# The forget gate's chain in the first head re-timed, and the transposes of the FoX heads grouped

## What was changed

The forget gate's weights get a semaphore and a load of their own, behind the second x slice and no longer among the constants; they are multiplied by the gain and split in three whole-tile operations and no longer in 32. pe_rows moves from the end of head 0's unit 5 to behind its tile 2, and the two halves of the log-sigmoid and the running sum move five slots up. In head 0 the cached keys and values are loaded ahead of the wait for the running sum, the log forget values are stored behind the decay loads, and only the decay store is waited for. For the first head GpSimd makes the norms' roots before it masks the decay. In SLOTS the three transposes of q and k all stand behind slot 9, those of p0 to p2 behind slot 27, and those of p3, pn and g behind slot 30.

```diff
@@ sp_start, sp_end
+            if u == 1:
+                sp.dma_start(self.wf[:], d["w_f"]).then_inc(self.wf_in.sem, 16)
-        sp.dma_start(self.wf[:], d["w_f"]).then_inc(self.consts.sem, 16)
...
-        self.n_const = 16 * (3 + len(K.loads))
+        self.n_const = 16 * (2 + len(K.loads))
 
     def sp_end(self, sp):
         sp.wait_ge(self.f_neg.sem, 1)
-        sp.dma_start(self.c.dram["decay"], self.nF[:]).then_inc(self.out.sem, 16)
+        sp.dma_start(self.c.dram["decay"], self.nF[:]).then_inc(self.decay_out.sem, 16)
+        sp.wait_ge(self.decay_out.sem, 16)
+
+    def sp_logf(self, sp):
         sp.dma_start(self.c.dram["out_logf"][:, 0:SEQ], self.lf[:, 0:SEQ]).then_inc(self.out.sem, 16)
         sp.dma_start(self.c.dram["out_logf"][:, SEQ:], self.lf[:, SEQ + PAST:]).then_inc(self.out.sem, 16)
-        sp.wait_ge(self.out.sem, 48)
@@ act_forget_weights
-        act_.wait_ge(self.consts.sem, self.n_const)
+        act_.wait_ge(self.wf_g.sem, 1)
         act_.wait_ge(self.zero.sem, 3)
-        for k in range(KT):
-            op = act_.activation(self.wfs[:, k, 0:HEADS], self.wf[:, k, :], ACT.Copy, scale=self.K.g_fox[:, k:k + 1])
-        op.then_inc(self.wf_hi.sem, 1)
+        act_.activation(self.wfs[:, :, 0:HEADS], self.wf[:], ACT.Copy).then_inc(self.wf_hi.sem, 1)
@@ dve_forget_weights
+        gain = self.K.g_fox[:].rearrange("p (k o) -> p k o", o=1).broadcast_to([P, KT, HEADS])
+        dve.wait_ge(self.wf_in.sem, 16)
+        dve.tensor_tensor(self.wf[:], self.wf[:], gain, ALU.mult).then_inc(self.wf_g.sem, 1)
         dve.wait_ge(self.wf_hi.sem, 1)
-        for k in range(KT):
-            op = dve.scalar_tensor_tensor(self.wfs[:, k, 32:48], self.wf[:, k, :], self.K.g_fox[:, k:k + 1],
-                                          self.wfs[:, k, 0:HEADS].bitcast(F32), ALU.mult, ALU.subtract)
-        op.then_inc(self.wf_lo.sem, 1)
+        dve.tensor_tensor(self.wfs[:, :, 32:48], self.wf[:], self.wfs[:, :, 0:HEADS].bitcast(F32),
+                          ALU.subtract).then_inc(self.wf_lo.sem, 1)
@@ FoxHead
     NAMES = ["new_qk", "q", "k", "s3", "s2", "s1", "s0", "sa", "sb", "p0", "p1", "p2", "p3", "pn", "g", "o", "on",
              "ont"]
-    SLOTS = [7, 8, 9, 12, 14, 16, 18, 20, 21, 25, 26, 27, 28, 29, 30, 32, 34, 37]
+    SLOTS = [9, 9, 9, 13, 15, 17, 19, 21, 22, 27, 27, 27, 30, 30, 30, 33, 35, 38]
@@ SyncE, behind the weight loads of a head
+                    sp.dma_start(H.ck[:], d["cache_k"][h]).then_inc(H.ck_in.sem, 16)
+                    sp.dma_start(H.cv[:], d["cache_v"][h]).then_inc(H.cv_in.sem, 16)
+
+                    if g is not None:
+                        H.negmax.wait(sp, g, TT)
                     else:
                         A.sp_end(sp)
-                    sp.dma_start(H.ck[:], d["cache_k"][h]).then_inc(H.ck_in.sem, 16)
-                    sp.dma_start(H.cv[:], d["cache_v"][h]).then_inc(H.cv_in.sem, 16)
-
-                    if g is not None:
-                        H.negmax.wait(sp, g, TT)
...
+                    if g is None:
+                        A.sp_logf(sp)
@@ GpSimd
+                if isinstance(g, int) and g == 0:
+                    H.var.wait(pool, g, 1)
+                    pool.tensor_tensor(H.rstd[:], H.ss[:], H.half[:], ALU.pow).then_inc(H.rst.sem, 1)
                 H.decay_in.wait(pool, g, TT)
...
-                H.var.wait(pool, g, 1)
-                pool.tensor_tensor(H.rstd[:], H.ss[:], H.half[:], ALU.pow).then_inc(H.rst.sem, 1)
+                if not (isinstance(g, int) and g == 0):
+                    H.var.wait(pool, g, 1)
+                    pool.tensor_tensor(H.rstd[:], H.ss[:], H.half[:], ALU.pow).then_inc(H.rst.sem, 1)
@@ ScalarE, head 0
                         if s == 26:
                             A.act_logits(act_)
+                            A.act_soft(act_)
                         if s == 31:
-                            A.act_soft(act_)
@@ VectorE, head 0
                             A.dve_rows(dve)
                             A.dve_logits(dve)
+                            A.dve_soft(dve)
                         if s == 31:
-                            A.dve_soft(dve)
-                        if s == 36:
                             A.dve_scan(dve)
@@ TensorE, head 0
                             if u == 4:
                                 A.pe_sums(pe)
-                            if u == 5:
-                                A.pe_rows(pe)
+                        if g is None and (u, t) == (5, 2):
+                            A.pe_rows(pe)
```

More of the change, by code:

```diff
@@ L320, in __init__ @@
         self.x_hi, self.x_lo, self.squared, self.added = s("a_x_hi"), s("a_x_lo"), s("a_squared"), s("a_added")
-        self.wf_hi, self.wf_lo, self.zero = s("a_wf_hi"), s("a_wf_lo"), s("a_zero")
+        self.wf_in, self.wf_g, self.wf_hi, self.wf_lo = s("a_wf_in"), s("a_wf_g"), s("a_wf_hi"), s("a_wf_lo")
+        self.zero, self.decay_out = s("a_zero"), s("a_decay_out")
         self.f_mm, self.f_mv, self.f_sum = s("a_f_mm"), s("a_f_mv"), s("a_f_sum")
@@ L920, in body @@
                         H.v_lo.wait(sp, g, 1)
-                    else:
-                        A.sp_end(sp)
                     sp.dma_start(H.ck[:], d["cache_k"][h]).then_inc(H.ck_in.sem, 16)
@@ L927, in body @@
                         H.negmax.wait(sp, g, TT)
+                    else:
+                        A.sp_end(sp)
                     row = d["decay"][bass.ds(h, 1)] if not isinstance(h, int) else d["decay"][h:h + 1]
@@ L943, in _ @@
             sp.wait_ge(H.out.sem, HEADS * 4 * 16)
+            sp.wait_ge(A.out.sem, 32)
         @block.gpsimd
```

## The program it belongs to

```python
h = _rms_norm(x, g_norm)
proj = h @ w_in
q, k, v, gate, f_logit = jnp.split(proj, [FOX_WIDTH, 2 * FOX_WIDTH, 3 * FOX_WIDTH, 4 * FOX_WIDTH], axis=-1)
q = _rms_norm(q.reshape(B, T, FOX_HEADS, FOX_HEAD_DIM), g_q)
k = _rms_norm(k.reshape(B, T, FOX_HEADS, FOX_HEAD_DIM), g_k)
logf = jax.nn.log_sigmoid(f_logit.astype(jnp.float32) + b_f.astype(jnp.float32))
F = jnp.cumsum(logf_all, axis=1)
...
logits = jnp.einsum('bqhd,bkhd->bhqk', q, k, preferred_element_type=jnp.float32) * FOX_SCALE
decay = jnp.swapaxes(fq, 1, 2)[..., :, None] - jnp.swapaxes(fk, 1, 2)[..., None, :]
p = jax.nn.softmax(jnp.where(mask, logits + decay, NEG_INF), axis=-1)
o = jnp.einsum('bhqk,bkhd->bqhd', p.astype(v.dtype), v)
o = o.reshape(B, T, FOX_WIDTH) * jax.nn.silu(gate)
return x + o @ w_out, (k, v, logf.astype(x.dtype))
```

## The kernel as it stood

| what | value |
|---|---|
| time, median of 3 runs (lowest to highest) | 2366.46 us (2363.36 to 2369.05) |
| the profiled execution: time, span | 2365.76 us, 2364.0 us |
| TensorE (PE) busy | 2235.4 us, 95% |
| VectorE (DVE), ScalarE (ACT), GpSimd (POOL) busy | 48%, 39%, 9% |
| PE busy in 18.8 to 26.0 us, granted clock | 0.06 us of 7.20, 0.72 |
| granted clock in 26.0 to 30.0 us | 0.65 |
| PE busy in 78 to 110 us, granted clock | 18.97 us of 32.00, 0.80 |
| PE busy in 180 to 247 us and in 247 to 314 us | 66.92 us of 67.00 in each |
| head 0: unit 5 starts, pe_rows starts, unit 6 starts (PE) | 62.42, 68.97, 70.15 us |
| a_F summed, negated and issued for the store (SyncE) | 84.96 us |
| cache_k issued, last of the b_decay loads issued | 87.40, 90.17 us |
| the weights of head 1's unit 2: load issued, used by ACT | 91.13, 100.92 us |
| b_decay_new: median from issue to landing | 9.5 us |
| the jobs of new_qk in two heads in a row start | 169.52, 230.55 us |

### One profiled run, no edit

One profiled execution on the slowest core, in us unless ns is written; L12 is line 12 of the kernel. 1 busy time (PEld: TensorE's weight loads), 2 busy tenths in 40 slices (PEclk: granted clock), 3 DMA queues, 4 the chain that ended last, 5 costly groups with the idle time before them and its releaser, 6 DMA issues. The chain is left out here.

```text
span 2364.0 us, 33512 instructions
## 1 busy us (share of the span) xinstructions
PE 2235.4 (95%) x11777; PEld 1896.9 (80%) x11777; DVE 1142.2 (48%) x2633; ACT 921.4 (39%) x1968; POOL 216.4 (9%) x234
## 2 busy tenths in 40 slices
PE   7799999999999999998997999997699999997998
PEld 5688888888888888877887878887689899986887
DVE  5444444444445544552223433224567777774222
ACT  5344444444444444442223333224345555543111
POOL 0100000000000000100000000004721111110000
PEclk9899999999999999999998999998999999998999
DMA  4233333333333323324323222323321111113331
GB/s 159 86 97 100 96 97 98 103 103 103 98 103 101 97 95 100 115 73 143 120 83 122 82 88 100 101 82 117 119 96 44 58 46 51 49 37 129 120 129 68
DMA packets 106110, 225.21 MB, mean 95 GB/s; under 512 B 10384, under 2 KB 45456, under 8 KB 105920
## 3 DMA queue, kind: packets, MB, share of 16 engines
q1 hardware_dynamic: 106048, 224.35, 29.2%
HBM read 191.42 MB, written 32.89 MB: 95 GB/s over the span
## 5 line engine op out<-in xcount | busy, mean ns | idle before, releaser
L216 PE MATMUL bank<-b_whi,x_hi 128*128 128x512 f32 x1024 | 413.5, 404 | 9.6 <-DVE b_wlo L199 9.6
L216 PE MATMUL bank<-b_whi,x_lo 128*128 128x512 f32 x1024 | 402.5, 393 | 0.0
L216 PE MATMUL bank<-b_wlo,x_hi 128*128 128x512 f32 x1024 | 402.4, 393 | 0.0
L199 DVE SCALAR_TENSOR_TENSOR b_wlo<-b_raw,g_fox,b_whi 128x512 fp32r<-128x512 f32 x256 | 180.8, 747 | 131.2 <-ACT b_whi L186 129.1
L216 PEld LDWEIGHTS bank<-b_whi,x_hi 128*128 128x128 f32 x1024 | 193.6, 189 | 47.0 <-DVE b_wlo L199 9.6
L216 PEld LDWEIGHTS bank<-b_whi,x_lo 128*128 128x128 f32 x1024 | 193.2, 189 | 42.2
L216 PEld LDWEIGHTS bank<-b_wlo,x_hi 128*128 128x128 f32 x1024 | 193.7, 189 | 33.8
L186 ACT ACTIVATE b_whi<-b_raw,g_fox 128x512 fp32r<-128x512 f32 x256 | 170.4, 714 | 78.6 <-PE bank L216 59.5
L216 PE MATMUL bank<-m_whi,x_hi 128*128 128x512 f32 x320 | 124.9, 390 | 0.8 <-DVE m_wlo L199 0.8
L216 PE MATMUL bank<-m_wlo,x_hi 128*128 128x512 f32 x320 | 124.6, 389 | 0.0
L216 PE MATMUL bank<-m_whi,x_lo 128*128 128x512 f32 x320 | 124.5, 389 | 0.0
(11 more groups left out here) (465 smaller groups left out, 5024.0 us busy)
## 6 DMA issues: line engine op xcount, KB each, us to landing
b_raw<-w_fox SPq DMA_DIRECT2D x128, 512.0 KB, 3.5
m_raw<-w_mla SPq DMA_DIRECT2D x40, 512.0 KB, 3.5
c_raw<-w_out SPq DMA_DIRECT2D x32, 512.0 KB, 3.5
g_raw<-w_out SPq DMA_DIRECT2D x32, 512.0 KB, 3.5
f_raw<-w_ukv SPq DMA_DIRECT2D x16, 512.0 KB, 3.5
queries<-e_q SPq DMA_DIRECT2D x16, 480.0 KB, 3.4
f_q<-queries SPq DMA_DIRECT2D x16, 480.0 KB, 3.3
e_raw<-w_uq SPq DMA_DIRECT2D x16, 384.0 KB, 3.3
```

The source lines that it names most:

```text
L199: op = eng.scalar_tensor_tensor(lo[:, k, :], raw[:, k, :], self.gain[:, K:K + 1], hi32[:, k, :], ALU.mult, ALU.subtract)
L216: op = eng.matmul(out, a, w[:, k, :], start=(first and k == 0 and i == 0), stop=(last and k == self.kk - 1 and i == len(pairs) - 1))
```

## Expected

TensorE was taken to bound the layer, standing only twice, in the first 110 us. Gains of 8.5 + 14.1 + 7 = 29.6 us gave 2336.9, predicted as 2337 us, range 2329 to 2348.

## Timing with the edit

Faster: a run takes 1.2% less time than it did.

The changed kernel takes 2336.86 us (median of 4 runs, 2336.07 to 2340.12) against 2367.13 us before: ratio 0.9877, 95% interval 0.9866 to 0.9889, about 30 us less. The profiled execution's span is 2335.0 us against 2364.0.

What follows compares the result with a forecast made beforehand.

Steps and rivals of the forecast that it cites:

- The gate's weights, 8.5 us: First 110 us: the 7.14 us wait and the low clock behind it go; gate products and unit 1 end 8.5 us earlier.
- Head 1, 14.1 us: Wait for normed q and k goes; head 1's unit 2 starts at 98 us and not 112.1, a gain of 14.1 us.
- the last step: Head 1's unit 2 weights, queued behind earlier decay loads, are split near 98 us, old scale; TensorE wants them at 96.7.
- the half microsecond that I put on it: Moving pe_rows in head 0 was credited with half a microsecond, counted within the 14.1 us.
- Grouping, 7 us: In 16 heads nine lone transpose jobs become three groups; about 8 us by the steps saved, counted as 7.
- six such steps go: 0.54 us a head: Each head loses six steps behind lone transpose jobs, 0.32 us and not 0.23 each; 0.54 us a head.
- The way to slower: Three jobs per slot delay weight splits; TensorE waits some 2 us in each of 15 heads; 2374 us; slower: 0.02.

## Review

### Why the prediction was right, and where not

**The main cause.** 23 of the 29 us come from two waits of TensorE in the first 112 us: 7.14 us for the gate's weights and 13.03 us for the normed q and k of head 0, each with a spell of low clock behind it. The first went because the weights have a load of their own and are split in three operations. The second went because GpSimd makes the norms' roots ahead of the masks and no longer waits for the decay with them, and because the decay loads are issued 6.7 us earlier than the 9.15 us already gained would put them, so that the weights queued behind them come in time. With the gate's weights alone put back the kernel took 2346.5 us and not 2336.9; with the masks ahead of the roots and the log-sigmoid and the running sum at their old slots it took 2348.9 us, with the first of these two alone 2343.2 and with the second alone 2343.0.

**The gate's weights, 8.5 us: held.** The gate products and unit 1 end 9.15 us earlier. Of that, about 0.7 us are no part of the change: the clock rose earlier inside unit 0, which ended at 18.09 us and not at 18.8. In four other kernels with this part unit 2 started at 27.3 to 27.6 us, 8.2 to 8.5 us earlier than before. That nothing behind it gives the time back was assumed, and it is shown: with the gate's weights alone put back, head 0's unit 2 starts 10.4 us later and the stretches behind keep their lengths (62.35, 901.4 and 1344.5 us). Those 10.4 us against 9.15 also show how much of the price is the clock's: the full rate came back 5.4 us after that restart and 2.8 us after the like one in the kernel before.

**Head 1, 14.1 us: held in size; the last step held by luck in part.** The roots come early, the wait goes, and a rest of 0.84 us stays, not for q and k but for unit 2's weights. The step was that these weights, queued behind decay loads that start some 6 us earlier, are split near 98 us on the scale of before, where TensorE wants them at 96.7. They were split at 88.9 us, which is 98.1 with the 9.15 us already gained, and the stretch measured 13.9 us. But the queue wasn't what held them: ScalarE had them at 84.04 us, 93.2 on the scale of before and 7.7 us earlier than there. VectorE took them up only at 87.53 us, behind its norms, values and gate, a step that the prediction didn't have. In the kernel with the log-sigmoid and the running sum late, the load does set the time: there the weights come at 90.31 us and TensorE waits 4.07 us for them. What the prediction didn't say is that the wait went by two parts together: with GpSimd masking the decay ahead of the norms' roots again 5.8 us come back by the stretches, with the log-sigmoid and the running sum at their old slots 5.3, with both 11.9. With both put back this stretch is still 4.1 us shorter than before, as the first transposes of the attention stand two slots later (2.3 us) and the decay's masks still start 2.0 us earlier, with the cached keys and values and two stores out of the way of its loads; the prediction had neither as a cause. Nor did moving the turn of the row norms (pe_rows) save TensorE anything: unit 6 starts 9.01 us earlier and unit 5 9.15, so the half microsecond that I put on it wasn't there; its use is that the decay loads start earlier.

**Grouping, 7 us: mis-sized; it measured about 5.2** (4.9 in the heads' stretch and, against the changed kernel with the old table, 0.3 in the last head's attention beside the output projection). The step that failed is "six such steps go: 0.54 us a head" (over 16 heads that is 8.6 us and not 8). The head's period fell by 0.35 us, from about 61.08 to 60.73. I had read the 0.32 us step behind a lone job as a price of the switch, 0.09 us over a plain step. It isn't: the transposes ahead of it are recorded as starting every 0.09 us, and the longer step is where the rest of their own time shows. TensorE's timeline before around a job of a single transpose shows it:

```profile
262.45 0.40 PE L216 MATMUL bank<-b_whi,x_lo 128*128 128x512 f32 x1
262.69 0.27 PE L858 MATMUL bank<-ident,b_p 128*128 128x128 f32 x1
262.72 0.47 PE L216 MATMUL bank<-b_whi,x_smp 128*128 128x512 f32 x1
263.03 0.39 PE L216 MATMUL bank<-b_wlo,x_smp 128*128 128x512 f32 x1
```

and after, around the group of nine:

```profile
236.27 0.39 PE L216 MATMUL bank<-b_whi,x_lo 128*128 128x512 f32 x1
236.50 1.14 PE L861 MATMUL bank<-ident,b_p 128*128 128x128 f32 x9
237.40 0.48 PE L216 MATMUL bank<-b_whi,x_hi 128*128 128x512 f32 x1
237.72 0.40 PE L216 MATMUL bank<-b_wlo,x_hi 128*128 128x512 f32 x1
```

From the start of the matmul ahead to the start of the second one behind, less two plain steps of 0.2275: one transpose adds 0.58 - 0.455 = 0.125 us, nine add 1.45 - 0.455 = 0.995. That is about 0.11 for each transpose and some 0.02 for the switch. The lone jobs of p0 to p2 (four, three and two transposes) added 0.455, 0.345 and 0.235, together 1.035: the group saves 0.04 us there and not 0.18. Most of the saving is elsewhere. new_qk with q and k fell from 1.635 to 1.495 us, mainly since the lone new_qk started 0.23 us late behind its matmul and the grouped one 0.09; and matmuls behind a lone job keep a step of 0.23 to 0.24 us for a tile or so, of which there are now fewer. The Trainium skill warns of such a reading in "Perfetto Trace Analysis", section "Tensor Engine Instruction (MATMUL, LD_WEIGHTS)": TensorE's end times are estimated from the size of the instruction and not observed. By that, recorded lengths are poor prices, and the trace agrees: plain matmuls are recorded 0.39 us long and step by 0.2275. Single starts proved poor prices here as well; only the sum over a job and the matmuls around it added up.

**The sum.** 8.5 + 14.1 + 7 = 29.6 against 29.0 by the profile (9.15 + 13.94 + 4.9 + 1.0; 0.3 of the last term belongs to the grouping) and about 30 by the medians. The total came out that close by luck in part: the grouping's missing 1.8 us met 0.7 us of earlier clock in head 0 and 0.7 us behind the heads, which is within the spread of untouched work.

**The way to slower**, three jobs at a slot crowding ScalarE and VectorE so that every head waits for weights, didn't come: behind 89 us TensorE has no wait for weights in the FoX heads, and 247 to 314 us are busy 67.00 of 67.00.

### What to carry to other kernels

Where a wait ends late for several reasons in a row, name the next one behind it before counting the gain: here the weights of head 1's unit 2 came right behind the norms, held by the decay loads or by VectorE's order, and clearing only one of the two ways gave about half. Price a small instruction between wide ones over the whole job and the matmuls around it, from start to start, and over two lengths of the job, so that its own time and the switch come apart. When TensorE restarts behind a wait, look at what it runs first: in the three kernels that ran all transposes first the full clock was back 6.5 to 8.5 us after the restart, in five restarts with 512-column matmuls at or near the front 2.8 to 5.4 us after it.

### What the runs showed of the hardware

128x128 fp32 transposes cost about 0.11 us each in the stream (0.125 us for one, 0.455 for four, 0.995 for nine), although their records start some 0.09 us apart in a lone job; the switch itself is worth about 0.02 us.

How long the clock stays low behind a wait went here with what ran first. Five restarts had 512-column matmuls at the front, at most behind three small products, and the full rate was back 2.8, 4.1, 4.6, 5.0 and 5.4 us after them (after waits of 7.14, 13.03, 4.07, 7.8 and 7.48 us). Three had eleven transposes and small products first and then a further 0.78 us of waiting, and it took 6.5, 8.0 and 8.5 us (after waits of 3.23, 8.74 and 10.98 us). In the kernel before with the new SLOTS alone that cost more than the 2.05 us by which the wait had shrunk; the granted clock was 0.50 in 106 to 116 us there, which is 1.2 of 2.4 GHz. Counted from the first 512-column matmul, the full rate was back after 3.1, 4.5 and 5.0 us in those three, which lies within the 2.8 to 5.4 us of the others. So of the 4.3 us between that kernel and the kernel before only 2.7 are the later first wide matmul (3.44 us behind the restart and not 0.70); the rest is no more than restarts differ by anyhow. No run has the transposes in front without the 0.78 us, so that it was the transposes and not the added wait is argued and not shown.

The work behind the last head's attention, which no edit touches, spread from 1280.6 to 1286.0 us over eight profiled executions, and the clock's first rise moved head 0's unit 1 from 19.14 us to between 19.8 and 20.07 in the kernels that have the early gate weights. The first is as much as the grouping is worth, the second is 0.7 to 0.9 us.
